# Dilated projections: ScalarE's squares ahead of the next chunk's rounding, GpSimd's remainders in two parts around its cosine product

## The chip, the core and the metric

One core of a Trainium2 chip runs the whole program. The metric is the device time of one execution in microseconds (us), as the median of several runs. The engines are TensorE (PE in the profile; its weight loads are PEld), VectorE (DVE), ScalarE (ACT), GpSimd (POOL) and the sync engine, which here only issues DMAs (SP). They run in parallel, each through its own instructions in order, and meet only at semaphores.

## What is computed

The reference is two transformer blocks on 512 tokens of width 1024. The change touches one part of the second block, the projections of its dilated window attention (cut to what matters):

```python
qkv = (h @ w_in).reshape(bsz, seq, A_N_GROUPS, 3, A_HEADS, A_HEAD_DIM)   # 1024 -> 9216 columns
for g, (window, dilation) in enumerate(A_GROUPS):                        # three groups
    q = rope(rms_norm(qkv[:, :, g, 0], q_gain[g]), positions)            # norm over the 64 of a head
    k = rope(rms_norm(qkv[:, :, g, 1], k_gain[g]), positions)
    v = qkv[:, :, g, 2]
    o, lse = dilated_window_attention(q, k, v, window, dilation)
```

Products are in float32 accuracy: each operand is split into a rounded high part and a remainder, and three products are summed (high by high, high by remainder, remainder by high).

## The kernel before

**Weights.** The 9216 columns come as 36 chunks of 256 columns, 128 x 2048 words (1 MB) each, through a ring of three slots that SP fills in order; a slot is loaded again when PE is done with it (`chunk_done`). Two steps make a chunk ready. `chunk_hi` (ACT, line 268) rounds it into one of two buffers; it waits for the chunk two before to be used up. `chunk_lo` (POOL, line 273) subtracts the rounded part from the raw weights in four instructions of 512 columns, in place in the ring, and PE may start on the chunk after the last of them (`halves_ready`).

**Halves.** A chunk gives two halves, h = 0 to 71, of 128 columns each: q (two halves), k (two), v (two), by group and by quarter of the heads. A q or k half is 24 matmuls of 512 columns on PE (lines 283 to 285); a v half is 48 of 256 (lines 2616 to 2618). Banks 5 and 6 take the halves in turn. Of the 72 halves 48 are q or k and are normed; the other 24 are v and only copied.

**What follows a normed half h.** ACT, in `evacuate(h)`, reads the bank three times: `Square` (2725), `Square` rounded (2726, which signals `dil_sq`), `Copy` of the raw values (2727, which frees the bank). DVE's `square_low` (2811) makes the remainder of the squares. PE sums the squares over each head with two matmuls (`pair_sums`, 2628 and 2629), which stand inside the next half h + 1, after the fourth eighth of it began (after 12 of its 24 matmuls), and wait there for DVE. ACT then takes `Ln` and `Exp` (2733, 2735), at the head of `evacuate(h + 1)`. DVE's `normed` (2805) scales the raw values. From there two ways part: SP swaps the halves of each head with four DMAs (`dil_swap`, 554), and POOL multiplies by the cosines (2788). DVE's `rotated` multiplies the swapped copy by the sines (2819) and adds (2822). DVE's order in a step is `square_low(h - 1)`, `rotated(h - 2)`, `normed(h - 1)`: the norm of a half stands behind the swap of the half before.

**Where the next chunk's steps stand.** After the second half of a chunk (odd h), ACT rounds the chunk after next, ahead of its three reads of the bank (line 2716). POOL subtracts for that chunk after the cosine product of that half (line 2790).

**Stages.** The first 18 halves run alone. Then come 24 attention pairs of heads, each with two or three halves of the next quarter (`dil_share`): scores (2645), masked maximum on DVE (2830), exponent on ACT (2753), probabilities on DVE (2839), transposes on PE (2663), their copy on ACT (2743), values on PE (2675). Every eighth pair opens a new quarter, and its scores wait for the last rotated half (`dil_out`) and for the last v half's copy (`dil_evac`, line 2718). After pair 23 eight pairs run without halves.

Of the kernel before, what the change touches and what calls it, by code (L numbers as in the profile page):

```python
# [44 lines left out]
CHW = 2048  # L45
# [9 lines left out]
CH_DIL = CH_SH + 3  # L55
# [72 lines left out]
def two_blocks(nc, wstream, x_t, ctx_t, vecs, consts, rope_t, gmask_t, dmask_t, iota_t, w_dt, w_router,  # L128
               we_gu, we_down, w_z, w_gate_fb, h2, ys, x_saved, out_t, dbg, stop):
    ctx = ExitStack()  # L130
    with ctx:
# [5 lines left out]
        def sem(name):  # L137

            if name in MOE_SEMS:
                name = BLOCK1_SEMS[6 + MOE_SEMS.index(name)]  # L140
            if name in TAIL_SEMS:
                name = BLOCK1_SEMS[TAIL_AT + TAIL_SEMS.index(name)]
            if name in BLOCK2_SEMS:
                name = BLOCK1_SEMS[BLOCK2_SEMS.index(name)]
            if name not in made:
                made[name] = ctx.enter_context(nc.semaphore(name))
            return made[name]
# [26 lines left out]
        def bank(b, n=512, off=0):  # L174
            return pf[:, b * 512 + off:b * 512 + off + n]
# [57 lines left out]
        def arrived(pe, c):  # L233
            pe.wait_ge(sem(f"slot{c % NSLOT}_full"), 16 * (c // NSLOT + 1))
# [16 lines left out]
        def run_of(c):  # L251

            return max(first for first in RUNS if first <= c)

        def whalf(c, part):

            first = run_of(c)
            if first in LO_APART:
                return rounded(WHL + (c - first) % 2 * 2 * CHW + part * CHW, CHW)
            if c in (CH_DIL, CH_DIL + 1) and not part:  # L260
                return rounded(R + 14336 + CHW * (c - CH_DIL), CHW)
            return ring_r[c % NSLOT][:, :] if part else rounded(HI_AT[first][(c - first) % 2], CHW)

        def chunk_hi(act, c):
            arrived(act, c)
            if c - 2 >= run_of(c):
                act.wait_ge(sem("chunk_done"), c - 1)
            act.activation(whalf(c, 0), ring[:, c % NSLOT, :], ACT.Copy).then_inc(sem("chunk_hi"), 1)  # L268

        def chunk_lo(pool, c):  # L270
            pool.wait_ge(sem("chunk_hi"), SPLIT.index(c) + 1)
            for q in range(0, CHW, 512):
                ins = pool.tensor_tensor(whalf(c, 1)[:, q:q + 512], ring[:, c % NSLOT, q:q + 512],  # L273
                                         whalf(c, 0)[:, q:q + 512].bitcast(F32), ALU.subtract)
            ins.then_inc(sem("chunk_lo"), 1)

        def halves_ready(pe, c):
            pe.wait_ge(sem("chunk_lo"), SPLIT.index(c) + 1)
# [2251 lines left out]
        def dil_norm(h):  # L2530

            hq, g, s, j = dil_half(h)
            return None if s == 2 else 12 * hq + 4 * g + 2 * s + j
# [168 lines left out]
        def dil_scalar(act):  # L2702
            def evacuate(h):

                hq, g, s, j = dil_half(h)
                before, n = dil_norm(h - 1) if h else None, dil_norm(h)
                if before is not None:
                    rstd(before)
                if j == 0:
                    act.wait_ge(sem("dil_half"), h // 2 + 1)  # L2710
                else:
                    act.wait_ge(sem("chunk_done"), CH_DIL + h // 2 + 1)
                    if h == 1:
                        act.wait_ge(sem("dil_loaded"), 80)
                    if h // 2 + 2 < 36:
                        chunk_hi(act, CH_DIL + h // 2 + 2)
                if n is None:
                    act.activation(dv(hq, g)[:, 2 * j:2 * j + 2, :].rearrange("p a b -> p (a b)"), bank(5 + h % 2),
                                   ACT.Copy).then_inc(sem("dil_evac"), 1)
                else:  # L2720
                    if n >= 2:
                        act.wait_ge(sem("dil_qn"), n - 1)
                    if n >= 1:
                        act.wait_ge(sem("dil_ss"), n)
                    act.activation(DSQ, bank(5 + h % 2), ACT.Square)
                    act.activation(DSQ_HI, bank(5 + h % 2), ACT.Square).then_inc(sem("dil_sq"), 1)
                    act.activation(DRAWS[n % 2], bank(5 + h % 2), ACT.Copy).then_inc(sem("dil_evac"), 1)

            def rstd(n):
# [50 lines left out]
        def dil_gpsimd(pool):  # L2780
            pool.wait_ge(sem("dil_loaded"), 80)
            for h in range(4 * NH):
                n = dil_norm(h)
                if n is not None:
                    pool.wait_ge(sem("dil_qn"), n + 1)
                    if n >= 1:
                        pool.wait_ge(sem("dil_out"), n)
                    pool.tensor_tensor(DCO, DQN, rope[:, 0, :], ALU.mult).then_inc(sem("dil_cos"), 1)  # L2788
                if h % 2 == 1 and h // 2 + 2 < 36:
                    chunk_lo(pool, CH_DIL + h // 2 + 2)  # L2790
            pool.wait_ge(sem("chunk_done"), CH_DIL + 36)
            pool.dma_start(XT, x_saved).then_inc(sem("dil_loaded"), 16)
            chunk_lo(pool, CH_DILO)
            chunk_lo(pool, CH_DILO + 1)
            pool.wait_ge(sem("dil_loaded"), 96)
# [1071 lines left out]
```

## Time and profile before

| | us |
|---|---|
| three runs: median (lowest, highest) | 3408.69 (3408.41, 3412.41) |
| the profiled execution: its own time | 3411.58 |
| the profiled execution: its span, first to last instruction | 3409.8 |
| PE busy | 3282.0 (96%) |
| PE weight loads busy | 2586.0 (76%) |
| DVE busy | 1598.6 (47%) |
| ACT busy | 1446.8 (42%) |
| POOL busy | 1318.3 (39%) |

The stage of the change lies between about 1719 and 2284 us of the span: halves 0 to 17 to 1840, then the pairs with halves. PE's busy time overlaps from one matmul to the next, so its share is no measure of how full it is; what is left over shows in the list of what PE waited for, and in the spacing of its matmuls.

### The profile page before, as it was taken

What the parts mean: (1) busy time and instruction counts of PE and PEld (TensorE: products, weight loads), DVE (VectorE), ACT (ScalarE), POOL (GpSimd) and SP (SyncE); (2) the same over time, 40 slices, a digit from 0 to 9 for tenths busy, and PEclk for the clock granted to TensorE, in tenths of its full rate; (3) what the DMA queues carried; (4) which work ended last, traced back from release to release, by engine and by line L of the source; (5) the groups of instructions that cost most, each with busy time, mean ns of one, the idle gap of its engine ahead of it and who ended that gap; (6) DMA issues with size and microseconds to landing.
All of it is one profiled execution on the core that took longest, in us unless ns stands there. A gap on an engine that the chain in (4) does not pass through costs nothing.

```text
span 3409.8 us, 44794 instructions
## 1 busy us (share of the span) xinstructions
PE 3282.0 (96%) x17252; PEld 2586.0 (76%) x17252; DVE 1598.6 (47%) x2234; ACT 1446.8 (42%) x1847; POOL 1318.3 (39%) x1068
## 2 busy tenths in 40 slices
PE   8999998999999999999899999999999998899999
PEld 5888886788666776666577888887888877688887
DVE  4555437456566666666644454545221142442121
ACT  4344445622345555555444555555222232442221
POOL 2322136544133333333345443424444443344443
PEclk9999999999999999999999999999999999999999
DMA  5211110254279999999733222231322211022222
GB/s 216 66 51 62 38 61 2 101 208 173 102 264 337 353 354 351 372 357 354 306 97 97 93 85 85 83 106 41 111 98 98 99 51 61 26 101 97 99 99 74
DMA packets 98532, 496.89 MB, mean 146 GB/s; under 512 B 22446, under 2 KB 22702, under 8 KB 49728
## 3 DMA queue, kind: packets, MB, share of 16 engines
q1 hardware_dynamic: 78480, 454.86, 37.4%
q0 software_dynamic: 19888, 39.73, 3.2%
q8 instruction: 116, 1.90, 0.2%
q14 instruction: 48, 0.39, 0.0%
HBM read 472.48 MB, written 40.89 MB: 151 GB/s over the span
## 4 chain that ended last, share of the span: by engine, by line
PE 43%; DVE 2%; ACT 2%; issue 2%; POOL 1%; DMA 1%; SPq 0%; ACTq 0%; POOLq 0%; DVEq 0%
PE ps L283 11%; PE ps L284 11%; PE ps L285 11%; PE ps L2675 1%; PE ps L2663 1%; PE ps L2645 1%; PE ps L2616 1%; PE ps L2618 1%; PE ps L2617 1%; DVE ps L2342 1%; POOL ring_r L273 1%; PE ps L3385 0%; PE ps L295 0%; PE ps L294 0%; PE ps L293 0%
## 5 line engine op out<-in xcount | busy, mean ns | idle before, releaser
L283 PE MATMUL ps<-arena_r,arena_r 128*128 128x512 f32 x2080 | 822.5, 395 | 9.4 <-DVE arena_r L3010 3.6
L284 PE MATMUL ps<-arena_r,arena_r 128*128 128x512 f32 x2080 | 812.1, 390 | 0.0
L273 POOL TENSOR_TENSOR ring_r<-ring,arena_r 128x512 fp32r<-128x512 f32 x400 | 555.0, 1418 | 644.8 <-ACT arena_r L268 644.8
L268 ACT ACTIVATE arena_r<-ring 128x2048 fp32r<-128x2048 f32 x166 | 316.9, 1910 | 407.5 <-PE ps L285 331.8
L273 POOL TENSOR_TENSOR arena_r<-ring,arena_r 128x512 fp32r<-128x512 f32 x264 | 335.1, 1301 | 381.1 <-ACT arena_r L268 381.1
L283 PEld LDWEIGHTS ps<-arena_r,arena_r 128*128 128x128 f32 x2080 | 391.7, 188 | 99.5 <-issue 10.7
L284 PEld LDWEIGHTS ps<-arena_r,arena_r 128*128 128x128 f32 x2080 | 392.0, 188 | 80.8 <-issue 1.9
L285 PE MATMUL ps<-arena_r,arena_r 128*128 128x512 f32 x1056 | 410.8, 389 | 0.0
L285 PE MATMUL ps<-arena_r,ring_r 128*128 128x512 f32 x1024 | 401.2, 392 | 0.0
L2214 DVE TENSOR_TENSOR arena_r<-arena,arena_r 128x2048 fp32r<-128x2048 f32 x132 | 301.9, 2288 | 173.1 <-ACT arena_r L2166 172.8
L2166 ACT ACTIVATE arena_r<-arena 128x2048 fp32r<-128x2048 f32 x132 | 250.4, 1910 | 118.9 <-DMA arena<-we_gu 108.9
L2114 PE MATMUL ps<-arena 128*128 128x512 f32 x528 | 242.3, 602 | 14.5 <-ACT arena L2183 14.4
L293 PE MATMUL ps<-arena_r,arena_r 128*128 128x256 f32 (+2 forms) x752 | 248.5, 330 | 0.7 <-DVE arena_r L315 0.7
L285 PEld LDWEIGHTS ps<-arena_r,arena_r 128*128 128x128 f32 x1056 | 198.2, 188 | 41.3
L285 PEld LDWEIGHTS ps<-arena_r,ring_r 128*128 128x128 f32 x1024 | 193.5, 189 | 41.8
L2099 PE MATMUL ps<-arena_r,arena_r 128*128 128x512 f32 x528 | 222.5, 421 | 2.6 <-issue 2.6
L2103 PE MATMUL ps<-arena_r,arena_r 128*128 128x512 f32 x528 | 207.2, 392 | 0.0
L2102 PE MATMUL ps<-arena_r,arena_r 128*128 128x512 f32 x528 | 206.1, 390 | 0.0
L3137 DVE TENSOR_TENSOR arena<-ps,arena 128x512 f32<-128x512 f32 x44 | 30.4, 691 | 364.6 <-PE ps L285 364.6
L2114 PEld LDWEIGHTS ps<-arena 128*128 128x128 f32 x528 | 95.5, 191 | 115.5 <-issue 108.5
L3105 ACT ACTIVATE arena<-arena 128x512 f32<-128x512 f32 x44 | 27.8, 632 | 343.4 <-DVE arena L3137 343.4
L2788 POOL TENSOR_TENSOR arena<-arena,rope 128x512 f32<-128x512 f32 x48 | 61.6, 1283 | 289.3 <-DVE arena L2805 289.3
(436 smaller groups left out, 5915.3 us busy)
## 6 DMA issues: line engine op xcount, KB each, us to landing
ring<-wstream SPq DMA_DIRECT2D x177, 1024.0 KB, 4.9
arena<-we_gu SPq DMA_DIRECT2D x132, 1024.0 KB, 8.3
arena<-we_down SPq DMA_DIRECT2D x66, 1024.0 KB, 7.6
arena<-arena SPq DMA_DIRECT2D x256, 64.0 KB, 2.0
arena<-ys SPq DMA_DIRECT2D x32, 512.0 KB, 8.4
arena<-wstream SPq DMA_DIRECT2D x24, 512.0 KB, 6.9
arena<-x_t SPq DMA_DIRECT2D x2, 2048.0 KB, 12.6
rope<-wstream SPq DMA_DIRECT2D x8, 512.0 KB, 8.6
```

Source lines behind the costliest of these rows:

```text
L268: act.activation(whalf(c, 0), ring[:, c % NSLOT, :], ACT.Copy).then_inc(sem("chunk_hi"), 1)
L273: ins = pool.tensor_tensor(whalf(c, 1)[:, q:q + 512], ring[:, c % NSLOT, q:q + 512], whalf(c, 0)[:, q:q + 512].bitcast(F32), ALU.subtract)
L283: pe.matmul(out, hi, rhs[0], start=start, stop=False)
L284: pe.matmul(out, hi, rhs[1], start=False, stop=False)
L285: return pe.matmul(out, lo, rhs[0], start=False, stop=stop)
L293: pe.matmul(out, a[0], b[0], start=start, stop=False)
L2099: mm = pe.matmul(bank(4 + s), x[0], hi[:, q * 512:q * 512 + 512], start=(k == 0), stop=False)
L2102: pe.matmul(bank(4 + s), x[0], lo[:, q * 512:q * 512 + 512], start=False, stop=False)
L2103: mm = pe.matmul(bank(4 + s), x[1], hi[:, q * 512:q * 512 + 512], start=False, stop=(k == KT - 1))
L2114: mm = pe.matmul(bank(2 * s + j), HIDT[s][:, k * P:k * P + P], expert_raw(s, 2)[:, k * D + j * 512:k * D + j * 512 + 512], start=(k == 0), ...
L2166: act.activation(expert_hi(s, j), expert_raw(s, j), ACT.Copy).then_inc(sem("moe_gu_hi"), 1)
L2214: dve.tensor_tensor(expert_lo(s, j), expert_raw(s, j), expert_hi(s, j).bitcast(F32), ALU.subtract).then_inc(sem("moe_gu_lo"), 1)
```

## The change

On ACT the rounding of the chunk after next moves behind the two squares of a normed odd half and ahead of the raw copy; for an odd v half it moves behind that half's copy. On POOL the four subtractions of that chunk are split: two ahead of the cosine product of the odd half, two behind it. The signal to PE still comes after the fourth. No instruction's shape changes, and there are as many of them.

```diff
-        def chunk_lo(pool, c):
+        def chunk_lo(pool, c, first=0, last=CHW):
             pool.wait_ge(sem("chunk_hi"), SPLIT.index(c) + 1)
-            for q in range(0, CHW, 512):
+            for q in range(first, last, 512):
                 ins = pool.tensor_tensor(whalf(c, 1)[:, q:q + 512], ring[:, c % NSLOT, q:q + 512],
                                          whalf(c, 0)[:, q:q + 512].bitcast(F32), ALU.subtract)
-            ins.then_inc(sem("chunk_lo"), 1)
+            if last == CHW:
+                ins.then_inc(sem("chunk_lo"), 1)
...
                     if h == 1:
                         act.wait_ge(sem("dil_loaded"), 80)
-                    if h // 2 + 2 < 36:
-                        chunk_hi(act, CH_DIL + h // 2 + 2)
+                following = j == 1 and h // 2 + 2 < 36
                 if n is None:
                     act.activation(dv(hq, g)[:, 2 * j:2 * j + 2, :].rearrange("p a b -> p (a b)"), bank(5 + h % 2),
                                    ACT.Copy).then_inc(sem("dil_evac"), 1)
+                    if following:
+                        chunk_hi(act, CH_DIL + h // 2 + 2)
                 else:
...
                     act.activation(DSQ, bank(5 + h % 2), ACT.Square)
                     act.activation(DSQ_HI, bank(5 + h % 2), ACT.Square).then_inc(sem("dil_sq"), 1)
+                    if following:
+                        chunk_hi(act, CH_DIL + h // 2 + 2)
                     act.activation(DRAWS[n % 2], bank(5 + h % 2), ACT.Copy).then_inc(sem("dil_evac"), 1)
...
                 n = dil_norm(h)
+                following = h % 2 == 1 and h // 2 + 2 < 36
+                if following:
+                    chunk_lo(pool, CH_DIL + h // 2 + 2, 0, CHW // 2)
                 if n is not None:
                     pool.wait_ge(sem("dil_qn"), n + 1)
                     if n >= 1:
                         pool.wait_ge(sem("dil_out"), n)
                     pool.tensor_tensor(DCO, DQN, rope[:, 0, :], ALU.mult).then_inc(sem("dil_cos"), 1)
-                if h % 2 == 1 and h // 2 + 2 < 36:
-                    chunk_lo(pool, CH_DIL + h // 2 + 2)
+                if following:
+                    chunk_lo(pool, CH_DIL + h // 2 + 2, CHW // 2, CHW)
```

## Rows read from the trace of the kernel before

**Rows 1.** What PE waited for, 1715 to 2300: total, times, longest.

```profile
PE ps L2628 <- DVE arena_r L2811: 8.8, 14, 1.1
PE ps L2645 <- DVE arena L2822: 3.9, 2, 2.0
PE ps L2675 <- ACT arena L2743: 3.8, 7, 0.9
PE ps L283 <- POOL ring_r L273: 2.9, 2, 1.5
PE ps L2616 <- POOL ring_r L273: 2.7, 3, 1.1
PE ps L2645 <- ACT arena L2718: 2.7, 1, 2.7
```

**Rows 2.** Engines' busy time by stretch: start:end, length, PE, PEld, DVE, ACT, POOL, granted clock.

```profile
1759.00:1799.00 40.00, 36.45 (x201) 31.11 (x202) 16.42 (x17) 18.40 (x26) 21.96 (x16) 1.00 0.34 106
```

**Rows 3.** Timeline, 1770 to 1775: half 7's end. Start, duration, engine, line, [idle before].

```profile
1770.75 1.92 ACT L268 ACTIVATE arena_r<-ring 128x2048 fp32r<-128x2048 f32 x1 [1.45 <-PE ps L285]
...
1772.57 0.57 ACT L2725 ACTIVATE arena<-ps 128x512 f32<-128x512 f32 x1
1772.73 0.39 PE L284 MATMUL ps<-arena_r,arena_r 128*128 128x512 f32 x1
...
1772.96 0.39 PE L285 MATMUL ps<-arena_r,ring_r 128*128 128x512 f32 x1
1773.05 0.59 ACT L2726 ACTIVATE arena_r<-ps 128x512 fp32r<-128x512 f32 x1
1773.52 0.60 ACT L2727 ACTIVATE arena<-ps 128x512 f32<-128x512 f32 x1
1773.66 0.69 DVE L2811 TENSOR_TENSOR arena_r<-arena,arena_r 128x512 fp32r<-128x512 f32 x1 [3.58 <-ACT arena_r L2726]
1774.27 0.68 DVE L2819 TENSOR_TENSOR arena<-arena,rope 128x512 f32<-128x512 f32 x1
...
1774.41 0.50 PE L2628 MATMUL ps<-arena_r 128*128 128x512 f32 x1 [1.06 <-DVE arena_r L2811]
```

**Rows 4.** Timeline, 1775 to 1786: from half 7's norm to the next chunk.

```profile
1776.57 0.75 DVE L2805 SCALAR_TENSOR_TENSOR arena<-arena,vec 128x512 f32<-128x512 f32 x1 [0.88 <-ACT arena L2735]
...
1777.35 2.41 SPq L554 DMA_DIRECT2D arena<-arena  x4
1777.40 1.29 POOL L2788 TENSOR_TENSOR arena<-arena,rope 128x512 f32<-128x512 f32 x1 [5.94 <-DVE arena L2805]
...
1778.65 6.37 POOL L273 TENSOR_TENSOR ring_r<-ring,arena_r 128x512 fp32r<-128x512 f32 x4
...
1781.17 1.02 DVE L2819 TENSOR_TENSOR arena<-arena,rope 128x512 f32<-128x512 f32 x1 [0.68 <-DMA arena<-arena]
...
1783.81 1.75 DVE L2805 SCALAR_TENSOR_TENSOR arena<-arena,vec 128x512 f32<-128x512 f32 x1
...
1785.08 0.39 PE L2616 MATMUL ps<-arena_r,arena_r 128*128 128x256 f32 x1 [1.06 <-POOL ring_r L273]
```

**Rows 5.** POOL's instructions by line, 1719 to 2284: busy, mean ns, idle before.

```profile
L273 POOL TENSOR_TENSOR ring_r<-ring,arena_r 128x512 fp32r<-128x512 f32 x136 | 189.2, 1422 | 23.8 <-ACT arena_r L268 23.8
```

**Rows 6.** Timeline, 2130 to 2140: the opening of the third quarter.

```profile
2133.05 1.81 DVE L2819 TENSOR_TENSOR arena<-arena,rope 128x512 f32<-128x512 f32 x1 [3.84 <-DMA arena<-arena]
...
2134.57 1.91 ACT L268 ACTIVATE arena_r<-ring 128x2048 fp32r<-128x2048 f32 x1 [5.24 <-PE ps L2618]
2134.89 1.65 DVE L2822 TENSOR_TENSOR arena<-arena 128x512 f32<-128x512 f32 x1
...
2136.38 0.58 ACT L2718 ACTIVATE arena<-ps 128x512 f32<-128x512 f32 x1
...
2137.06 1.58 PE L2645 MATMUL ps<-arena 64*128 64x128 f32 x12 [1.96 <-DVE arena L2822]
```

**Rows 7.** Timeline, 2105 to 2115: probabilities and transposes with little between them.

```profile
2109.32 0.62 DVE L2839 TENSOR_SCALAR arena<-arena,small 128x768 f32<-128x768 f32 x1
...
2111.12 0.81 PE L2663 MATMUL ps<-cst,arena 128*128 128x128 f32 x6
```

## The prediction

> **What bounds the kernel now.** I read the page first: PE is busy 96% of the span, ACT 42% and POOL 39%, so a moved ACT or POOL step is worth only what PE waits for it. The next view is the list of PE's waits between 1715 and 2300, the stage of the change. Six kinds carry nearly all of it [rows 1]: the squares' remainders (8.8 us in 14 waits), the first scores of a quarter behind the last rotated half (3.9 in two) or the last v copy (2.7 in one), chunk remainders from POOL (2.9 and 2.7, five waits), and ACT's copies of the transposes (3.8). The change can reach all but the last: 8.8 + 3.9 + 2.7 + 2.9 + 2.7 = 21.0 us in 22 waits. A wait costs a little more than its row: matmuls follow each other by 0.23, and over the wait of 1.06 the spacing was 1.45, so 1.22 were lost, 0.16 more [rows 3]. The ceiling is 21.0 + 22 x 0.16 = 24.5 us. The clock gives nothing: it is granted at 1.00 (the 2.4 GHz level) in the stage [rows 2].
>
> **The squares.** In [rows 3] half 7 has ended, ACT rounds a chunk from 1770.75, and its first square starts at 1772.57, 1.82 later. The remainder of the squares follows 1.09 after the first square (1773.66), takes 0.69, and PE goes on at 1774.41; its own slot for the sums would have been 1772.96 + 0.23 = 1773.19. Moved ahead, the square starts at about 1770.75, the remainder at 1771.84 and ends at 1772.53, 0.66 before the slot. So the wait goes. All rows of this kind over 0.2 us have this form, an odd half behind a rounding; of the 14, three stand in the halves without attention (3 x 1.06 = 3.2) and eleven share the other 5.6. Worth 8.8 + 14 x 0.16 = 11.0 us. I keep 1.0 back: in the even halves the remainder meets POOL's cosine product more closely, and three or four small waits can grow by 0.3. Term: 10.0.
>
> What is moved behind pays little. The rounding starts 0.48 x 2 = 0.96 later (the spacing of two squares [rows 3]); the raw copy still ends when it did, since the same three reads and one rounding stand before its end, so the bank, the copies of the transposes and the exponents behind it on ACT keep their times. That is why I leave the 3.8 us of [rows 1] where they are. The wait for the chunk's load now stands in front of the rounding and the raw copy only; the page has 4.9 us to landing for it, and it is issued a chunk (some 12 us) ahead, so it is free. SP's queue gets nothing new; its swaps come when the norm does.
>
> **The remainders of the chunk.** In [rows 4] the cosine product of half 7 starts at 1777.40, the four subtractions at 1778.65, and they end at 1785.02; PE wanted the chunk at 1785.08 - 1.06 - 0.16 = 1783.86. Now the first two start when the rounding ends, 1770.75 + 0.96 + 1.92 = 1773.63, and at 1.42 each [rows 5] end at 1776.5. Beside them DVE runs the rotated half (from 1774.27) and then the norm. Here the rows show what the early start costs: the sine product took 0.68 at 1774.27 with POOL idle [rows 3] and 1.81 beside the subtractions [rows 6]; the norm took 0.75 and 1.75 [rows 4]; the add 1.65 beside them [rows 6]. So the sine product ends near 1775.9 and the add near 1777.0, the last part of it undisturbed. The norm would have been ready 2.16 after the sums (1774.41 to 1776.57), now 1775.4, but queues on DVE until 1777.0 and ends at 1777.75: 0.4 later than before, though PE is 1.2 earlier. The cosine product then ends at 1779.1, the last two subtractions at 1779.1 + 2 x 1.42 = 1781.9, 3.1 earlier than before. PE, 1.22 and some restarts earlier, wants them at about 1782.4. Spare: 0.5.
>
> The Trainium skill speaks against this overlap (SBUF — State Buffer, Who interferes with whom): a VectorE instruction with two SBUF inputs and a GpSimd one that reads SBUF exclude each other, and the one that comes second waits for the whole of the first. By it a DVE instruction would lose at most one subtraction, 1.4; the rows have 1.0 to 1.1 and agree. That cost is in the sum above without the page.
>
> The third chunk of each group of three is closer: its cosine product stands behind two swaps (1777.35 to 1781.17, 3.8 us each [rows 4]) that follow one another, so it gains the two subtractions, 2.84, and little else, against a wait of up to 1.5 and a PE that is some 1.5 earlier: even, give or take 0.5. Worth: 2.9 + 2.7 + 5 x 0.16 = 6.4; I keep 5 x 0.3 = 1.5. Term: 4.9.
>
> **The first scores of a quarter.** At 2137.06 two things release them together [rows 6]. The v copy ends at 2136.38 + 0.58 = 2136.96 behind a rounding from 2134.57; moved ahead it ends at 2135.15. The rotated half: swap landed at 2133.05, sine product 1.81 and add 1.65 beside four subtractions. With two of these done before the cosine product, POOL is through 2.84 earlier, about as the swap lands, and the two take 0.68 and 0.69 from there: 2134.5 to 2135.5, the later if the norm of that half lost 1.0 to POOL. PE without a wait would come at 2137.06 - 1.96 = 2135.1. So of each 1.96 some 0.5 to 0.9 stays; of the 2.7 at the first quarter, bounded by the copy alone, 2.7 - 1.82 = 0.9 plus some 0.2 for the rotated half. Worth 2.7 + 3.9 + 3 x 0.16 = 7.1, kept 1.1 + 2 x 0.7 = 2.5. Term: 4.6.
>
> **Sum.** 10.0 + 4.9 + 4.6 = 19.5 us off the stage. All after it hangs on PE and moves along. The profiled execution took 3411.58 with a span of 3409.8; it is 2.9 above the median, and its span would become 3390.3. Taken off the median: 3408.7 - 19.5 = 3389.2.
>
> **The rivals.** *POOL still late*: the second two subtractions stay behind the cosine product, that behind the norm, that behind the swaps. If DVE loses all three of its instructions (3 x 1.0 more), the norm ends at 1778.3 or later and the five waits return. Price: the second term, 4.9: 3394.1. For it speaks the 0.5 of spare; against it that an instruction can only be held while POOL runs, until 1776.5. *ACT or the probabilities next*: among the pairs PE, no longer held at the squares, runs into the transposes, which want probabilities that ACT and DVE make no earlier. In [rows 7] they are done at 2109.94 and PE starts at 2111.12; the spare is 1.2, and 0.4 to 1.2 of it goes. Price: the squares among the pairs, 5.6 + 11 x 0.16 less what is kept, about 6.7: 3395.9. This is one of the closest of these places, so it would cost a part of that price at the others. *Slower*: POOL's early half holds DVE in 24 odd normed halves, beside its softmax work. It decides from the point where DVE has no idle time left in front of what PE waits for; then one held instruction, 1.0 us, shows in each: 24.0 lost, and the second term too, against 14.6 won: 3418.1. Against it: DVE is busy 16.4 of 40 us [rows 2]. *Nothing*: PE's order and waits stay and another signal comes as late; 3408.7. Against it: the steps in [rows 3] depend on nothing else.
>
> **How the numbers follow.** Forecast 0.70, POOL still late 0.11, probabilities next 0.11, slower 0.05, nothing 0.03. The forecast's own range goes from the ceiling, 24.5 and up to 0.7 of restarts (3383.5), to 3393 (all terms kept back twice). With the two partial cases the range is 3383.5 to 3396.5, which holds 0.92 of the chance less what lies at its edges. A measurement of this kernel can tell 0.2%, 6.8 us, from no change; the first three cases are all beyond it. Faster 0.92, same 0.03, slower 0.05.
>
> **What would show it.** Right: PE's waits on line 2811 fall from 8.8 to under 2; on line 273 (after: the same subtraction) from 5.6 to under 2; the scores' from 6.6 to under 3; the waits on the transposes' copies stay near 3.8; DVE's lines 2819, 2822 and 2805 grow in mean. Wrong: these waits come back under another name, at the transposes or at the values, or PE's 273 waits stay while DVE's norm starts later against the half's end.

## The result, and the profile after

The changed kernel takes 3383.31 us (median of five runs, 3377.01 to 3391.32) against 3408.69 (five runs, 3408.09 to 3412.41). The ratio is 0.9926, with an interval of 0.991 to 0.9942: 25.4 us faster. The forecast was 3389.2, so direction and place were right and the gain was put too small by 5.9; the time lies 0.2 under the low end of the range. The profiled execution of the changed kernel took 3380.2, its span is 3378.4.

What PE waited for in the stage of the change, in the kernel after (lines are one to seven higher than in the kernel before; 2676 was 2675, 2646 was 2645, 284 was 283). Columns: total us, times, longest.

```profile
PE ps L2676 <- ACT arena L2747: 2.4, 6, 0.4
PE ps L2646 <- DVE arena L2829: 2.0, 1, 2.0
PE ps L284 <- DVE arena_r L2369: 1.0, 1, 1.0
```

This list answers [rows 1]. The squares (8.8 in 14) are gone altogether, and so are both kinds of waits for POOL (2.9 and 2.7). Of the scores' three waits (3.9 and 2.7) one is left, 2.0, at the first quarter. The copies of the transposes have 2.4 in six; in the same stretch of the kernel before they have 2.9 in six, and the seventh of [rows 1], 0.9, lies behind the stage. The third line is the stage's first matmul, which waits in either kernel.

The busy time by engine over 40 us that begin, as in [rows 2], some 40 us into the stage; below it the whole stage. Columns: start:end, length, then PE, PEld, DVE, ACT, POOL (busy, instructions), granted clock, DMA share, GB/s.

```profile
1752.00:1792.00 40.00, 40.00 (x221) 34.47 (x221) 15.17 (x17) 19.62 (x28) 24.88 (x19) 1.00 0.34 105
1712.11:2252.96 540.85, 536.25 (x3527) 464.13 (x3528) 242.82 (x408) 291.47 (x442) 243.05 (x184) 1.00 0.30 93
```

In these 40 us PE now runs 221 matmuls where it ran 201, without a gap, and DVE is busy for 15.2 instead of 16.4. The second line is how I measure the stage from here on: from PE's first projection matmul to the reload of the saved input, which POOL issues right behind the last half. It takes 540.85 us; the kernel before took 564.31:

```profile
1719.38:2283.69 564.31, 540.47 (x3527) 462.69 (x3528) 267.48 (x408) 292.00 (x442) 249.81 (x184) 1.00 0.29 89
```

PE and ACT are busy about as long in either kernel. DVE is busy 24.7 us less and POOL 6.8 less, with the same instructions (408 and 184): they were held by each other before, and now are less. The prediction had expected the opposite.

Half 7's end in the kernel after answers [rows 3, 4]. Timeline columns: start, duration, engine, line, [idle before it and who ended it].

```profile
1760.50 1.92 ACT L268 ACTIVATE arena_r<-ring 128x2048 fp32r<-128x2048 f32 x1
...
1762.50 2.99 POOL L273 TENSOR_TENSOR ring_r<-ring,arena_r 128x512 fp32r<-128x512 f32 x2 [2.22 <-ACT arena_r L268]
1762.78 1.55 DVE L2826 TENSOR_TENSOR arena<-arena,rope 128x512 f32<-128x512 f32 x1 [1.44 <-DMA arena<-arena]
1764.37 1.66 DVE L2829 TENSOR_TENSOR arena<-arena 128x512 f32<-128x512 f32 x1
...
1765.95 0.74 DVE L2812 SCALAR_TENSOR_TENSOR arena<-arena,vec 128x512 f32<-128x512 f32 x1
...
1766.62 0.68 DVE L2818 TENSOR_TENSOR arena_r<-arena,arena_r 128x512 fp32r<-128x512 f32 x1
...
1766.78 1.68 POOL L2795 TENSOR_TENSOR arena<-arena,rope 128x512 f32<-128x512 f32 x1 [1.29 <-DVE arena L2812]
...
1768.42 2.54 POOL L273 TENSOR_TENSOR ring_r<-ring,arena_r 128x512 fp32r<-128x512 f32 x2
...
1770.54 0.97 DVE L2826 TENSOR_TENSOR arena<-arena,rope 128x512 f32<-128x512 f32 x1 [3.24 <-DMA arena<-arena]
...
1771.12 0.28 PE L2617 MATMUL ps<-arena_r,arena_r 128*128 128x256 f32 x1
```

ACT's rounding ended at 1762.42. The two early subtractions hold DVE's two instructions of the half before (1.55 and 1.66 where 0.68 is undisturbed), as predicted. Then POOL does the cosine product and the last two subtractions, 1766.78 to 1770.96, while DVE, done with the next half's remainder of squares at 1767.30, waits for the swap, which lands at 1770.54. So these two fall where DVE has nothing to do, but for their last 0.42 us, beside which the sine product took 0.97. In the kernel before all four stood behind the cosine product and ran on past the swap's landing, beside both of DVE's rotation steps [rows 4, 6].

DVE's three steps on a normed half over the stage, in the kernel before and below in the kernel after: busy us, mean ns | idle before.

```profile
L2819 DVE TENSOR_TENSOR arena<-arena,rope 128x512 f32<-128x512 f32 x48 | 51.4, 1071 | 32.0 <-DMA arena<-arena 32.0
L2822 DVE TENSOR_TENSOR arena<-arena 128x512 f32<-128x512 f32 x48 | 46.7, 974 | 1.7
L2805 DVE SCALAR_TENSOR_TENSOR arena<-arena,vec 128x512 f32<-128x512 f32 x48 | 37.9, 791 | 30.8 <-ACT arena L2735 30.8
```

```profile
L2826 DVE TENSOR_TENSOR arena<-arena,rope 128x512 f32<-128x512 f32 x48 | 38.3, 799 | 56.4 <-DMA arena<-arena 56.4
L2829 DVE TENSOR_TENSOR arena<-arena 128x512 f32<-128x512 f32 x48 | 38.1, 793 | 1.7
L2812 DVE SCALAR_TENSOR_TENSOR arena<-arena,vec 128x512 f32<-128x512 f32 x48 | 35.9, 748 | 37.5 <-ACT arena L2739 37.4
```

The sine product's mean falls from 1071 ns to 799 and the add's from 974 to 793. DVE's idle time in front of the sine product grows from 32.0 us to 56.4: it is through earlier with what stands ahead and waits longer for the swap. POOL's subtraction fell with them, from the 1422 of [rows 5] to 1333 ns.

### The profile page after: what moved, and what is told of

It reads as the page before. It is cut to its first block, busy times and chain, and to the rows that moved or that the text cites. A ratio compares the mean times of both kernels' runs of the same rounds, so it can differ in the third digit from the quotient of the medians.

```text
span 3378.4 us, 44794 instructions
## 1 busy us (share of the span) xinstructions
PE 3276.4 (97%) x17252; PEld 2585.8 (77%) x17252; DVE 1572.4 (47%) x2234; ACT 1447.8 (43%) x1847; POOL 1311.8 (39%) x1068
## 4 chain that ended last, share of the span: by engine, by line
PE 45%; DVE 2%; ACT 2%; issue 1%; DMA 1%; POOL 1%; SPq 0%; ACTq 0%; POOLq 0%; DVEq 0%
PE ps L284 11%; PE ps L286 11%; PE ps L285 11%; PE ps L2676 1%; PE ps L2617 1%; PE ps L2619 1%; PE ps L2618 1%; PE ps L2664 1%; PE ps L2646 1%; DVE ps L2343 1%; ACT arena_r L268 0%; PE ps L296 0%; PE ps L295 0%; PE ps L294 0%; DMA arena<-arena 0%
## 5 line engine op out<-in xcount | busy, mean ns | idle before, releaser
L273 POOL TENSOR_TENSOR ring_r<-ring,arena_r 128x512 fp32r<-128x512 f32 x400 | 543.5, 1388 | 717.9 <-ACT arena_r L268 717.9
L294 PEld LDWEIGHTS ps<-arena_r,arena_r 128*128 128x128 f32 (+1 forms) x752 | 142.5, 190 | 23.4 <-issue 10.2
## 6 DMA issues: line engine op xcount, KB each, us to landing
arena<-x_t SPq DMA_DIRECT2D x2, 2048.0 KB, 12.5
```

The lines of the kernel that those rows point to most:

```text
L294: pe.matmul(out, a[0], b[0], start=start, stop=False)
```

## The experiments

Edits are against the kernel after, if nothing else is said.

### How long the stage is: the same kernels again

`r_after` and `r_after_2` are the kernel after, `r_before` and `r_before_2` to `r_before_4` the kernel before, with nothing edited.

> The changed kernel once more. In its first profile the stage was 23.4 shorter, but the stretch ahead of it, whose instructions are the same, had also ended 7.3 earlier (PE's first projection matmul at 1712.1 against 1719.4). Theory E (that stretch differs from execution to execution, whatever the kernel): here it ends between 1711 and 1722, not the same as before, and the stage is again 540 to 542. Rival F (the change itself shortens the stretch ahead): it ends at 1712 within 1.5.

> The kernel before, unchanged, run as one of the kernels compared. So far the four other kernels were 2.6 to 4.4 us faster than the kernel before by more than their stage differs. Theory G (the stretches outside the stage vary by execution, and the kernel before as the comparison's own runs just sits differently in them): this one too comes out 2 to 5 us under the kernel before, with a stage of 564 to 565. Rival H (any edit, wherever it is, moves the stretches outside): ratio 1.000 within 0.0005.

> The kernel before, nothing changed. Every changed kernel so far gained 1.8 to 7.0 us more by the clock than its stage did, and the first profile of the kernel before had 2845.5 us outside the stage, where twelve changed ones have 2829.7 to 2840.3 (mean 2837.2) and a first repeat had 2839.0. Theory S, scatter: the kernel before spends the same outside the stage as the changed ones; over the three repeats of it the profiles give a mean outside of 2835 to 2839. Theory T, the changes also shorten the rest by about 4 us: the three give a mean of 2840 to 2845. Stage by both 564.0 to 564.8, ratio 0.999 to 1.001.

> The kernel before again: theory S puts the mean outside the stage over the repeats at 2835 to 2839, theory T at 2840 to 2845. Stage by both 564.0 to 564.8.

> The kernel before once more, third of three profiles: theory S 2835 to 2839 outside the stage in the mean, theory T 2840 to 2845. Stage by both 564.0 to 564.8.

> The changed kernel, nothing more, beside the repeats of the kernel before on the same chip. Theory S: the difference of the medians to all runs of the kernel before in this call is the stage's 23.5, give or take 2, and 2835 to 2839 lie outside the stage. Theory T: the difference is 26 to 30, against repeats of the kernel before that stay at a ratio of 1.000. Stage by both 540.5 to 541.4.

Measured: the four repeats of the kernel before have ratios of 1.0001, 1.0002, 0.9997 and 0.9995 to its other runs, all within 0.0005 of 1. So `r_before` came out at rival H's number and not 2 to 5 us lower, as theory G had it. The kernel after came out at 0.9919 [0.9903, 0.9936] and 0.9904 [0.9886, 0.9922], medians of 3380.33 and 3377.14, which are 28.4 and 30.6 under the kernel before on the same chip. Its stage took 541.05 and 540.98 in the profiles. That of the kernel before took 564.50, 567.73, 567.77 and 567.83. The last three are 3.0 over the highest that either theory allowed and 3.4 over the first two, with the same list of waits but for 0.5. Their difference is the granted clock. One place in the first profile of the kernel before: ten us by engine, as above, and from the timeline in them the scores' first matmuls behind the wait for the v copy.

```profile
1836.00:1846.00 10.00, 7.34 (x43) 6.19 (x42) 5.36 (x8) 3.39 (x4) 7.12 (x6) 1.00 0.29 105
```

```profile
1839.88 1.58 PE L2645 MATMUL ps<-arena 64*128 64x128 f32 x12 [2.66 <-ACT arena L2718]
```

The same place in `r_before_2`, in the same two views:

```profile
1829.00:1839.00 10.00, 7.34 (x40) 6.22 (x39) 4.32 (x6) 2.72 (x3) 7.46 (x7) 0.83 0.37 117
```

```profile
1833.71 2.94 PE L2645 MATMUL ps<-arena 64*128 64x128 f32 x12 [2.66 <-ACT arena L2718]
```

The stretch at the low clock by itself, in `r_before_2`:

```profile
1833.40:1836.81 3.41, 3.10 (x13) 2.56 (x14) 0.11 (x1) 0.16 (x1) 3.41 (x3) 0.50 0.54 226
```

PE has waited 2.66 us in both. In one the clock stays at 1.00 (2.4 GHz) and twelve matmuls take 1.58; in the other it falls to 1.2 GHz for 3.41 us (0.50; 0.83 in the mean of ten us) and they take 2.94. `r_before_2` to `r_before_4` have two such stretches in the stage, the first two profiles of the kernel before none, and (567.8 - 564.4) / 2 = 1.7 us is what one costs, which is half of its 3.41 us. The three profiles of the kernel after have one each, behind the one wait it keeps at the first quarter. With 1.7 taken off for each, the stage is 564.3 to 564.5 in all five profiles of the kernel before and 539.2 to 539.4 in all three of the kernel after. **The change shortens its stage by 25.1 us**, and by 25.4 without this correction in the mean: (564.31 + 564.50 + 567.73 + 567.77 + 567.83) / 5 = 566.4, against 541.0.

On the question of the time outside the stage, the three new repeats spent 2833.1, 2833.0 and 2843.1 there, 2836.4 in the mean, in theory S's range; the changed kernel 2838.2, also in it. But the difference of the medians, 30.6, was beyond both theories. From the end of the stage on the kernel before took 1119.7 to 1126.1, the kernel after 1121.6 to 1125.4. Up to its beginning it was 1712.7 to 1719.4 and 1708.2 to 1713.0, though the instructions there are the same. The three differences of medians, 25.4, 28.4 and 30.6, are 0.3 to 5.5 more than the stage gives. The stretch ahead spreads most. `r_after` ended it at 1708.2, under the range of theory E, which had it differ by execution, and further from rival F's 1712. Over all profiles it ended at 1712.7 to 1719.4 in the five of the kernel before (1715.7 in the mean) and at 1708.2 to 1719.6 in the thirteen of the changed kernels (1714.1). The two overlap almost wholly, so no effect of the change on it is shown; a small one, of a microsecond or two, isn't excluded.

All stages, with the number of low-clock stretches and the length without them, 1.7 each:

| kernel | stage | low stretches | stage without | against after | median, ratio to before |
|---|---|---|---|---|---|
| before (five) | 564.3 to 567.8 | 0 or 2 | 564.4 | +25.1 | 3408.69 |
| after (three) | 540.9 to 541.1 | 1 | 539.3 | 0 | 3383.31, 0.9926 |
| `e1_act_only` | 555.3 | 2 | 551.9 | +12.6 | 3395.34, 0.9961 |
| `e2_pool_only` | 568.0 | 2 | 564.6 | +25.3 | 3407.56, 0.9994 |
| `e3_vcopy_only` | 562.7 | 0 | 562.7 | +23.4 | 3403.74, 0.9985 |
| `e10_no_vcopy` | 546.9 | 2 | 543.5 | +4.2 | 3386.78, 0.9939 |
| `e4_all_ahead` | 550.5 | 1 | 548.8 | +9.6 | 3389.69, 0.9947 |
| `e8_split_1_3` | 546.2 | 1 | 544.5 | +5.2 | 3384.4, 0.9932 |
| `e9_split_3_1` | 543.5 | 0 | 543.5 | +4.2 | 3384.39, 0.9931 |
| `e7_hi_last` | 541.1 | 0 | 541.1 | +1.8 | 3380.58, 0.9914 |
| `e6_turn_first` | 538.4 | 1 | 536.7 | -2.6 | 3376.66, 0.9905 |
| `e6_again` | 537.9 | 1 | 536.2 | -3.1 | 3373.95, 0.9902 |

The kernels from `e1_act_only` on have one profile each (`e6_turn_first` two, the second as `e6_again`, 0.5 apart); repeats of one kernel agree within 0.2 once the low clock is taken off. The expectations of the runs below give stages without this distinction; I read them by both columns.

### Which part brings what

`e1_act_only` keeps the moved rounding and puts the four subtractions back behind the cosine product:

```diff
-                if following:
-                    chunk_lo(pool, CH_DIL + h // 2 + 2, 0, CHW // 2)
...
-                    chunk_lo(pool, CH_DIL + h // 2 + 2, CHW // 2, CHW)
+                    chunk_lo(pool, CH_DIL + h // 2 + 2)
```

> ScalarE's move alone; GpSimd subtracts all four pieces after the cosine product, as before. Stage length below is from PE's first projection matmul to GpSimd's reload of the saved x: 564.3 us before, 540.9 after (23.4 less). Theory A (each part takes its own waits): PE's waits for the squares fall from 8.8 to under 1, the scores' waits from 6.6 to 4 to 6 since the rotated half still ends beside four subtractions, and GpSimd's waits of 5.6 stay or grow to 8, as PE comes 1.2 earlier and the rounding 1.0 later: stage 9 to 13 us shorter than before. Rival B (GpSimd's remainder is the real pace of the halves without attention): what the squares give there comes back as waits on GpSimd, those reach 9 or more, and the stage is 7 or less shorter.

PE's waits in its stage:

```profile
PE ps L2646 <- DVE arena L2827: 5.6, 3, 2.0
PE ps L2617 <- POOL ring_r L273: 5.2, 3, 3.1
...
PE ps L284 <- POOL ring_r L273: 3.1, 2, 1.9
```

Measured: the squares' waits are gone, those for POOL grow from 5.6 to 8.3 us and the scores keep 5.6. The stage is 9.0 shorter than before as it stands, 12.5 without the low clock; the time says 13. That is theory A, with POOL's waits 0.3 over its range. PE comes earlier and meets a POOL that doesn't.

`e2_pool_only` is the opposite, the split subtractions with the rounding ahead of the squares as before:

```diff
-                following = j == 1 and h // 2 + 2 < 36
+                    if h // 2 + 2 < 36:
+                        chunk_hi(act, CH_DIL + h // 2 + 2)
...
-                    if following:
-                        chunk_hi(act, CH_DIL + h // 2 + 2)
...
-                    if following:
-                        chunk_hi(act, CH_DIL + h // 2 + 2)
```

> GpSimd's split alone; ScalarE rounds ahead of the squares, as before. Theory A: GpSimd's waits fall from 5.6 to under 1, the squares' stay at 8 to 10, the scores' stay near 6 because the v copy still stands behind a rounding; stage 5 to 8 us shorter than before. Rival C (the early pieces hold VectorE, which shares time with GpSimd): the squares' remainders, now beside the subtractions, are later by up to 0.8 in each of the 24 odd normed halves, the squares' waits grow by 5 or more and the stage is less than 2 shorter, or longer.

PE's waits in its stage (`issue`: the profile shows nothing that it waited for):

```profile
PE ps L2629 <- DVE arena_r L2815: 15.5, 17, 1.4
PE ps L2646 <- issue: 3.9, 2, 2.0
...
PE ps L2646 <- ACT arena L2719: 2.7, 1, 2.7
```

Measured: the waits for POOL are gone, and the squares' waits rise from 8.8 in 14 to 15.5 in 17. The timeline of half 7's end shows how:

```profile
1766.38 2.96 POOL L273 TENSOR_TENSOR ring_r<-ring,arena_r 128x512 fp32r<-128x512 f32 x2 [1.28 <-ACT arena_r L268]
...
1767.30 0.90 DVE L2815 TENSOR_TENSOR arena_r<-arena,arena_r 128x512 fp32r<-128x512 f32 x1 [3.58 <-ACT arena_r L2727]
...
1768.25 0.50 PE L2629 MATMUL ps<-arena_r 128*128 128x512 f32 x1 [1.27 <-DVE arena_r L2815]
```

With the rounding first, the early subtractions start right ahead of the remainder of the squares, which takes 0.90 instead of 0.69, and PE waits 1.27 instead of 1.06. The loss that I had feared of POOL's early half is real, but it falls on the squares. The stage is 3.7 longer as it stands, of which 3.4 are clock; what POOL gives and what the squares take cancel, and the time agrees (0.9994, 0.9983 to 1.0004). That is rival C.

`e3_vcopy_only` moves the rounding behind the copy of an odd v half alone, and nothing else (the subtractions as in `e1_act_only`):

```diff
                 else:
+                    if following:
+                        chunk_hi(act, CH_DIL + h // 2 + 2)
...
-                    if following:
-                        chunk_hi(act, CH_DIL + h // 2 + 2)
                     act.activation(DRAWS[n % 2], bank(5 + h % 2), ACT.Copy).then_inc(sem("dil_evac"), 1)
```

> Only the copy of an odd v half goes ahead of the rounding; the normed halves and GpSimd are as before. Theory A: the first quarter's wait for the copy (2.7) falls by 0.5 to 1.0, where the rotated half ends, and the other two (3.9) stay since the rotated half still ends at the same time: stage 0.5 to 1.5 shorter. Rival D (the copy alone is the wait): all three fall by 1.8 each, stage 4 to 5.5 shorter.

Measured: 1.7 off the stage, between the two expectations. The scores' three waits fall from 6.6 to 4.4: the first from 2.66 to 1.43 and the other two, which theory A had staying, from 1.96 to 1.49 each. Those for POOL grow from 5.6 to 6.1.

`e10_no_vcopy` is the kernel after without that part:

```diff
                 if n is None:
+                    if following:
+                        chunk_hi(act, CH_DIL + h // 2 + 2)
                     act.activation(dv(hq, g)[:, 2 * j:2 * j + 2, :].rearrange("p a b -> p (a b)"), bank(5 + h % 2),
                                    ACT.Copy).then_inc(sem("dil_evac"), 1)
-                    if following:
-                        chunk_hi(act, CH_DIL + h // 2 + 2)
```

> The changed kernel with the copy of an odd v half behind the rounding, as before. Theory A (the scores' waits are set by the copy too): the three come back to 1.9 to 2.7 each, about 6 in all instead of 2.0, and the stage is 3.5 to 4.5 longer than 540.9. Rival Q (the rotated half alone sets them): 2.0 to 3 in all, stage within 1.

Measured: 6.0 longer than after as it stands, over the expected range; 4.2 without the low clock, in it. The scores' three waits are back at 3.9 and 2.7. So the same line of code is worth 1.7 alone and 4.2 beside the others: at these three places two things release PE, and taking one away uncovers the other.

Together: ACT's part gives 12.5, POOL's nothing, both 25.1. Each part's loss falls on what the other one moves.

### Where the cut in the subtractions belongs

`e4_all_ahead` puts all four ahead of the cosine product, `e8_split_1_3` one ahead and three behind, `e9_split_3_1` three ahead and one behind.

```diff
-                    chunk_lo(pool, CH_DIL + h // 2 + 2, 0, CHW // 2)
+                    chunk_lo(pool, CH_DIL + h // 2 + 2)
...
-                if following:
-                    chunk_lo(pool, CH_DIL + h // 2 + 2, CHW // 2, CHW)
```

> The changed kernel with all four subtractions ahead of the cosine product. Theory A (what counts is that the remainder no longer waits for the norm, the swaps and the cosine product): no waits on GpSimd, stage within 1 of 540.9. Rival C (VectorE, held longer beside four pieces in a row, takes the place): the norm of an odd half ends 1.5 to 2 later, the scores' waits grow from 2.0 to 4 or more, and the stage is 2 to 6 longer than 540.9.

```diff
-                    chunk_lo(pool, CH_DIL + h // 2 + 2, 0, CHW // 2)
+                    chunk_lo(pool, CH_DIL + h // 2 + 2, 0, CHW // 4)
...
-                    chunk_lo(pool, CH_DIL + h // 2 + 2, CHW // 2, CHW)
+                    chunk_lo(pool, CH_DIL + h // 2 + 2, CHW // 4, CHW)
```

> The changed kernel with one subtraction ahead of the cosine product and three behind it. Theory M (the window decides: the swap lands 3.8 after the norm, when the cosine product and two subtractions, 1.29 + 2 x 1.27 = 3.8, are just through; a third one runs beside the rotated half): the mean of the sine product on line 2826 rises from 0.80 to 0.95 or more, the remainder of the third chunk ends 1.3 or more later and PE waits for it 0.8 to 1.5 at three places; stage 2.5 to 6 longer than 540.9. Rival N (fewer pieces ahead free VectorE for the norm, which makes up for the third piece behind): stage within 1 of 540.9.

```diff
-                    chunk_lo(pool, CH_DIL + h // 2 + 2, 0, CHW // 2)
+                    chunk_lo(pool, CH_DIL + h // 2 + 2, 0, 3 * CHW // 4)
...
-                    chunk_lo(pool, CH_DIL + h // 2 + 2, CHW // 2, CHW)
+                    chunk_lo(pool, CH_DIL + h // 2 + 2, 3 * CHW // 4, CHW)
```

> The changed kernel with three subtractions ahead of the cosine product and one behind it. With four ahead the stage was 9.7 longer than with two, VectorE's four instructions of 1.5 to 1.8 in a row. Theory O (the cost is that the third and fourth piece reach into the norm, which every later step hangs on): the norm's mean rises from 0.75 to 0.85 or more, and the stage is 1.5 to 6 longer than 540.9. Rival P (only the fourth piece does it, as it reaches the squares of the next half): stage within 1 of 540.9.

Measured, without the low clock: 9.6, 5.2 and 4.2 longer than the even cut. The first is rival C's direction and beyond its range; the other two are in the ranges of theories M and O. With all ahead, the timeline of half 7's end is:

```profile
1763.44 6.37 POOL L273 TENSOR_TENSOR ring_r<-ring,arena_r 128x512 fp32r<-128x512 f32 x4 [2.19 <-ACT arena_r L268]
1763.76 1.53 DVE L2824 TENSOR_TENSOR arena<-arena,rope 128x512 f32<-128x512 f32 x1 [1.47 <-DMA arena<-arena]
1765.32 1.66 DVE L2827 TENSOR_TENSOR arena<-arena 128x512 f32<-128x512 f32 x1
1766.90 1.78 DVE L2810 SCALAR_TENSOR_TENSOR arena<-arena,vec 128x512 f32<-128x512 f32 x1
1768.60 1.76 DVE L2816 TENSOR_TENSOR arena_r<-arena,arena_r 128x512 fp32r<-128x512 f32 x1
...
1770.42 0.50 PE L2629 MATMUL ps<-arena_r 128*128 128x512 f32 x1 [1.37 <-DVE arena_r L2816]
```

DVE loses about 1.0 in each of four instructions, one beside each subtraction, and the fourth is the remainder of the next half's squares, for which PE then waits 1.37. That is the mechanism of the rival *Slower*, at three of its 24 places, and with four subtractions ahead instead of two. Over the stage the squares have 4.3 us of waits again, the scores 6.9. Three ahead touch the norm as well (its mean is 857 ns against 748) and leave 4.6 at the scores and 1.3 at the squares. One ahead brings POOL's lateness back (PE's waits in `e8_split_1_3`):

```profile
PE ps L2646 <- DVE arena L2829: 3.4, 3, 1.3
...
PE ps L2617 <- POOL ring_r L273: 2.9, 3, 1.9
```

In both of these cuts the sine product's mean is near that of the kernel before again (busy us, mean ns | idle before; `e8_split_1_3`, then `e9_split_3_1`):

```profile
L2826 DVE TENSOR_TENSOR arena<-arena,rope 128x512 f32<-128x512 f32 x46 | 48.1, 1046 | 48.7 <-DMA arena<-arena 48.7
```

```profile
L2826 DVE TENSOR_TENSOR arena<-arena,rope 128x512 f32<-128x512 f32 x47 | 46.6, 992 | 54.3 <-DMA arena<-arena 54.3
```

The even cut has 799. So two is the best of the cuts tried: an undisturbed cosine product and two subtractions are 1.29 + 2 x 1.27 = 3.8 us of POOL's work, and the swap takes 3.8 [rows 4].

### What else ACT could do in another order

`e7_hi_last` moves the rounding behind the raw copy too:

```diff
+                    act.activation(DRAWS[n % 2], bank(5 + h % 2), ACT.Copy).then_inc(sem("dil_evac"), 1)
                     if following:
                         chunk_hi(act, CH_DIL + h // 2 + 2)
-                    act.activation(DRAWS[n % 2], bank(5 + h % 2), ACT.Copy).then_inc(sem("dil_evac"), 1)
```

> The changed kernel with the rounding behind all three reads of the bank instead of two, 0.48 later. It measures how much room the subtractions have in front of PE. Theory K (the third chunk of each group of three just makes it, as its last subtraction ended within 0.1 of PE's start in the changed kernel's trace): PE waits on line 273 again, 0.3 to 0.5 at two or three places, stage 0.7 to 2 longer than 540.9. Rival L (there is room of a microsecond or more): no such waits, stage 540.4 to 541.2.

Measured: no wait for POOL comes back, so the subtractions bear a later rounding by another half microsecond. The stage is as long as after's by its row, but it holds no low-clock stretch, so 1.8 longer without; the scores wait at all three quarters, 3.0 us instead of 2.0.

`e6_turn_first` goes at the term that the prediction left where it was: ACT's copy of a pair's last transposes (line 2747) moves ahead of the rounding, where the half in question is followed by one. `ahead(p)` is true for these pairs.

```diff
-            def evacuate(h):
+            def evacuate(h, aside=None):
...
                     if following:
+                        if aside is not None:
+                            aside()
                         chunk_hi(act, CH_DIL + h // 2 + 2)
...
-                if p:
+                if p and not ahead(p - 1):
                     turned(p - 1, 1)
...
-                    evacuate(h)
+                    evacuate(h, (lambda: turned(p, 1)) if h == share[-1] else None)
```

> The changed kernel, and where a pair's last half is odd, the second transposes' copy goes ahead of the rounding too. This is for the 3.3 us that PE still waits for these copies (7 waits, six of them 0.39 to 0.41). Theory I (the rounding in front of the copy is the wait): they fall to 1.0 or less, stage 2 to 3 shorter than 540.9. Rival J (the copy waits for PE's transposes, so the rounding and the raw copy behind it get later, and with them the subtractions): the stage is the same or up to 3 longer, and PE waits on line 273 again.

> The kernel with the transposes' copy ahead of the rounding once more, with more rounds. Its stage was 538.4, 2.5 shorter than the changed kernel's. Theory I: 538.0 to 538.8 again, and a median 26 to 30 under the kernel before. Rival R (that stage was a chance of its execution): 540 or more.

Measured: in the stage the copies' waits are gone, and what PE still waits for is (`e6_again`)

```profile
PE ps L2646 <- DVE arena L2838: 1.9, 1, 1.9
PE ps L284 <- DVE arena_r L2369: 1.0, 1, 1.0
```

The stage is 2.6 and 3.1 shorter than after's, and the times are 3376.66 and 3373.95: ratios of 0.9905 [0.9887, 0.9923] and 0.9902 [0.9888, 0.9916] to the kernel before. The second is 33.0 under it, more than the 26 to 30 expected, and its stage is 0.1 under the range. By its stage this kernel beats both; by its whole time it isn't told apart from the kernel after, whose ratios were 0.9926, 0.9919 and 0.9904. Its six waits of 0.4 were worth as much as the list says, 2.4, and a little for each.

## Why the prediction was right or wrong

**The view that bounds it** was right: PE's list of waits accounts for 24.2 of the 25.1 us (below), and every kind of wait in [rows 1] that the change was to reach went, but for 2.0 at the first quarter.

**The squares** went as described, from 8.8 us in 14 waits to none. The term was 10.0 and should have been 12.8; this is one of the two steps that failed. Its price for a wait, row + 0.16, came from the first matmul behind it [rows 3]. The second one comes late as well. In the timeline of the kernel before the next two behind it are

```profile
1774.75 0.40 PE L2629 MATMUL ps<-arena_r 128*128 128x512 f32 x1
1774.98 0.39 PE L283 MATMUL ps<-arena_r,arena_r 128*128 128x512 f32 x1
```

From the last matmul ahead of the wait (1772.96) to 1774.98 are 2.02, where three spacings of 0.23 make 0.69: the wait of 1.06 cost 1.33, 0.27 more than its row. Matmul by matmul, start against start in the two traces and six matmuls on, the 14 places give 12.75 = 8.8 + 14 x 0.28. And the 1.0 kept back for small new waits was not lost: none came.

**The remainders of the chunk** were sized 4.9 and gave 6.5 by the same measure: 5.6 + 5 x 0.18, with nothing of the 1.5 kept back. The path was right in detail: the norm was to end 4.12 behind the rounding's end and ended 4.27 behind it (1766.69), the last subtraction 8.3 and 8.5. But the spare at half 7 was 0.16 (1770.96 to 1771.12) where I had 0.5, so *POOL still late* was closer than I put it: in `r_after` one wait of 0.2 for POOL is back, and one subtraction fewer ahead made it true in `e8_split_1_3`.

**The first scores** were sized 4.6 and gave 4.4. The 2.5 kept back was near the 2.0 that stayed, but not in the places I gave: two quarters lost all of their wait, and the first kept 2.0. There the swap took 3.22 to issue (2.96 at the same place of the kernel before, 2.41 at half 7), and the last rotated half came late (timeline of the kernel after):

```profile
1814.55 3.22 SPq L555 DMA_DIRECT2D arena<-arena  x4
...
1819.17 0.69 DVE L2826 TENSOR_TENSOR arena<-arena,rope 128x512 f32<-128x512 f32 x1 [4.65 <-DMA arena<-arena]
1819.89 0.69 DVE L2829 TENSOR_TENSOR arena<-arena 128x512 f32<-128x512 f32 x1
1820.63 2.07 PE L2646 MATMUL ps<-arena 64*128 64x128 f32 x10 [1.99 <-DVE arena L2829]
```

DVE was undisturbed there (0.69 and 0.69), so what is left of this wait is the swap and the two steps behind it, and nothing of POOL. The prediction had taken this quarter to be bounded by the v copy; with the copy alone moved, in `e3_vcopy_only`, 1.43 stayed.

**The transposes' copies** were to stay; inside the stage they went from 2.9 to 2.4, worth 0.5. **The sum** by these: 12.8 + 6.5 + 4.4 + 0.5 = 24.2 of the 25.1; the rest is spread over waits too small for the list. Term by term the forecast of 19.5 was 2.8 short at the squares, 1.6 at the remainders, 0.2 over at the scores, and had neither the 0.5 of the copies nor the 0.9 of the rest: 5.6. It was short because 5.0 us were kept back of which 2.0 stayed, and because a restart was priced 0.16 instead of 0.18 to 0.28. The ceiling of 24.5 was passed. Taken off the median, the stage's 25.1 would give 3383.6; the 0.3 from there to the measured time is less than executions of one kernel differ by. (All terms kept back twice are 24.5 - 10.0 = 14.5 and give 3394.2, where the prediction has 3393; the ends of its range don't hang on it.)

**What was expected of DVE** is the second step that failed: *DVE's lines 2819, 2822 and 2805 grow in mean*. They fell, by 272, 181 and 43 ns. I looked at what two subtractions would newly meet ahead of the cosine product, where the rows have a loss of 1.0 each. What four of them met behind it, and two no longer would, I counted at the opening of a quarter and nowhere else. The runs with other cuts, with means of 1046 and 992 for the sine product, lose 5.2 and 4.2 of the gain. But shorter steps of DVE are not the gain by themselves: in `e2_pool_only` DVE is busy 247.0 us in the stage, against 267.5 before and 242.8 after, and the stage is no shorter. That this step is why too much was kept back is argued; no run separates it.

**The rivals.** *ACT or the probabilities next* didn't come: the list shows no wait on probabilities in the stage. *Slower* came in `e4_all_ahead`, with four ahead, at some places only. *Nothing* is what POOL's part alone gives.

**The clock.** The prediction said that it gives nothing, since it is granted at 1.00 in [rows 2]. That row was of 40 us without a low stretch. In one execution the stage of the kernel before has none or two such stretches and that of the kernel after has one, each worth 1.7 us.

## What to carry to other kernels

When a step of one engine is split around another, count what it leaves as well as what it comes to: here the split was worth 12.6 us beside ACT's move, and of four cuts the best was the one that fits POOL's work into the 3.8 us in which VectorE waits for a transfer anyway. The worth of two parts of a change need not add up to that of both: 12.5 and nothing made 25.1. Price a wait of PE by start against start until the usual spacing is back, not by its row, and compare a stage between fixed instructions, with the granted clock beside it, where whole runs differ by more than the question.

## What the runs showed of the hardware that I had not expected

**Who holds whom depends on who is first.** The section on the chip says that the engines meet only at semaphores; these two also hold each other. In the kernel after, DVE's remainder of squares started at 1766.62 and took its usual 0.68; POOL's cosine product started 0.16 later, at 1766.78, and took 1.68 instead of 1.29 [rows 4]. POOL's cosine products over the stage of the kernel after (busy us, mean ns | idle before):

```profile
L2795 POOL TENSOR_TENSOR arena<-arena,rope 128x512 f32<-128x512 f32 x48 | 66.2, 1380 | 198.9 <-DVE arena L2812 198.9
```

Where a subtraction was first, DVE's instruction took 1.5 to 1.8. The Trainium skill (SBUF — State Buffer, Who interferes with whom) says that the order of issue decides which of the two is blocked; these rows agree, with 0.4 lost on POOL's side and 0.8 to 1.1 on DVE's.

**A short fall of the clock behind the same wait comes in one execution and not in the next**: after 2.66 us without a matmul it stayed at 2.4 GHz in four of the five profiles of the kernel before and fell to 1.2 GHz in `r_before_2`, and behind the 1.99 of the kernel after it fell in all three. **Executions of one kernel spread by up to 22 us** (3394.84 to 3416.89 in 29 runs of the kernel before), and this stage has little part in it: 564.3 to 564.5 in five profiles without the low clock, and up to 3.4 us more with it.
